# New SBUF homes for the output projection's weights and for the x tiles that meet it

## The chip, the cores and the metric

The kernel runs on one Trainium2 chip, the same program on all 8 cores, each on its own share of the data; no core talks to another. The metric is device time in microseconds (us) of the slowest core. A core has TensorE (PE) for matmuls, VectorE (DVE), ScalarE (ACT), GpSimd (POOL) and SyncE (SP), each with its own instruction stream; streams meet only at semaphores. Data come from HBM by DMA. The SP queue issues the plain loads and stores; the POOL queue issues the loads that also cast float32 weights to bfloat16. SBUF, the on-chip memory, is laid out by hand: every tile has a fixed byte offset per partition, and several tiles share bytes at different times.

## The reference, cut to what matters

One layer of a hybrid decoder trunk, then a final norm:

```python
xn   = rms_norm(x, norm_mix)
b_g, c_g, xc, u = split(xn @ w_in, 4)
v    = c_g * xc
conv_out = b_g * sum(conv_w[k] * v_ext[:, k:k + L] for k in range(3))   # v_ext = past rows, then v
h_t  = lam_bar * h_{t-1} + b_bar u_t                                    # complex, per group
y    = Re(c h_t) + d * u;  z = gelu(y)
ssm_out = z * sigmoid(z @ w_glu + b_glu)
x    = x + concat(conv_out, ssm_out) @ w_out
x    = x + (silu(hn @ w_gate) * (hn @ w_up)) @ w_down                   # hn = rms_norm(x, norm_ffn)
y    = rms_norm(x, norm_final)
```

D is 1024, the feed-forward width 2816. A core holds one prompt of 2048 positions and 16 samples of 8 positions: 2176 positions, 17 tiles of 128. The outputs are y, the last conv rows and the last states.

## The kernel before, in words

**Stages.** PE's order is written out by hand. (1) The 17 x tiles are normed, transposed into `XT`, and projected to u (`UB`). (2) Four channel groups j = 0 to 3 are worked in a staggered loop: projections `cx(j)` and `bm(j)` (L295), the scan's inputs `e_prompt(j)` with the table `BLT` as stationary operand, and `y_out(j)` (L369, L374). Group j's scan is on DVE (`scan_part`, L858 to L892), with one product on POOL (`back`, L1129), and uses the tables `COS[j % 2]` and `SIN[j % 2]`; its short convolution is on ACT and DVE (`tap`, `taps` L844) in `VX[j % 2]`. (3) After group 3: `e_sample` (L335, the last reader of `BLT`), `y_out(3)`, `glu` (L387, 5 chunks with `WGLU`), then `w_out` (L398): 17 tiles of 16 matmuls, each 128x512, with `WOUT` streaming. DVE adds each result to an x tile `X2[t % 8]` (L1068) after one wait for the norm's gains (`LDG2`); ACT and DVE norm it, and from t = 3 on PE transposes tile t - 3 behind each `w_out(t)` (`tr`, L275). (4) `gate_up` (L413) and `down` (L427), whose weights `WGU`, `WD` and whose products `ACT_` reuse all of this memory.

**POOL's queue** is in program order: in its loop over groups `back(i, 0)`, loads of the next `WIN` slots, `back(i, 1)`; after the loop it waits for the last projections out of two `WIN` slots, loads `WGLU` (4 loads), waits for `e_sample`, and loads `WOUT` (8 loads), since those 8 tiles lie on `BLT`:

```python
BLT = T("BLT", 87040, [128, 4, 8, 2, 128], BF16)
WOUT = [T("WOUT%d" % k, 87040 + k * 2048, [128, D], BF16) for k in range(8)]
```

**SP's queue** in that stretch: x tiles 0 and 1 (homes: the tables COS0 and SIN0, free after group 2's scan), x tiles 2 and 3 (COS1 and SIN1, free after group 3's scan), the stores of the states, the gains `G2B`, x tiles 4 to 7 (on `CA3` and `VX`), then per tile a store of the new x and a later reload.

**Memory that matters here.** `COS`/`SIN` 133888 to 150272; `WIN` six slots of 2048 bytes from 162560, `WGLU` on the first two; `BLT` 87040 to 103424; `CA3` 103424 to 112128 (group 3's convolution); `VX0` 103424 to 114304 (last used by group 2). `PJ((m, 4))` is the end of the last matmul of projection block m; `LV(("cm", j, 1))` and `RTP((j, 1))` the last reads of group j's tables; `TPV((2, 0))` and `HAL(("o", 2))` the last reads of `VX0`.

Of the kernel before, what the change touches and what calls it, by code (L numbers as in the profile page):

```python
# [10 lines left out]
BF16 = mybir.dt.bfloat16  # L11
# [5 lines left out]
D = 1024  # L17
# [65 lines left out]
def program(counts, known):  # L83
# [12 lines left out]
    wglu_d = dt_in("wglu", [4, 128, 512])  # L96
    wout_d = dt_in("wout", [8, 128, D])
# [8 lines left out]
    with ExitStack() as st, nc.allow_non_contiguous_dma(reason="small param layouts"):  # L106
# [3 lines left out]
        T = lambda name, off, shape, dt=F32: nc.alloc_sbuf_tensor_at(name, list(shape), dt, offset=base + off)  # L110
# [6 lines left out]
        MIX = [T("MIX%d" % k, 34816 + k * 4352, [128, NPOS], BF16) for k in range(8)]  # L117
        UB = [T("UB%d" % j, 69632 + j * 4352, [128, NPOS], BF16) for j in range(4)]
        BLT = T("BLT", 87040, [128, 4, 8, 2, 128], BF16)
        WOUT = [T("WOUT%d" % k, 87040 + k * 2048, [128, D], BF16) for k in range(8)]  # L120
        VX = [T("VX%d" % i, 103424 + i * 10880, [128, 10, NC_]) for i in range(2)]
        XR = [T("XR%d" % i, o, [128, D]) for i, o in enumerate((103424, 107520, 111616, 115712, 174848, 178944))]
        X2 = [T("X2_%d" % i, 133888 + i * 4096, [128, D]) for i in range(4)]
        X2 += [T("X2_%d" % (4 + i), 103424 + i * 4096, [128, D]) for i in range(4)]
        XN = [T("XN%d" % i, o, [128, D], BF16) for i, o in enumerate((119808, 121856, 158944, 192384))]
        ZR = [T("Z%d" % i, 125184 + i * 4352, [128, 2, 4, NC_], BF16) for i in range(2)]
        IDF = T("IDF", 123904, [128, 2, 128])
# [11 lines left out]
        WGLU = T("WGLU", 162560, [128, 4, 512], BF16)  # L139
# [20 lines left out]
        def mt(name, shape, dt=F32):  # L160
# [45 lines left out]
        LDGLU, LDWO, LDWD = sig("ldglu"), sig("ldwo"), sig("ldwd")  # L206
# [6 lines left out]
        TR, PJ, KTM, EP, ES, YP, GL, WO, GU, DN = (  # L213
            sig(n) for n in ("tr", "pj", "ktm", "ep", "es", "yp", "gl", "wo", "gu", "dn"))
# [11 lines left out]
        PP, MKP, CHP, RTP = (sig(n) for n in ("pp", "mkp", "chp", "rtp"))  # L226
# [33 lines left out]
        def tensor(e):  # L260
# [194 lines left out]
            e.wait_ge(*LDGLU(3))  # L455
            for q in range(5):
                glu(q)
            e.wait_ge(*LDWO(7))
            for t in range(NTILE):
                w_out(t)  # L460
                if t >= 3:
# [281 lines left out]
        def vector(e):  # L743
# [290 lines left out]
            es = PSUM[:, 4:8, 0:128].rearrange("p k (r j b) -> p r j k b", r=2, j=4)  # L1034
# [42 lines left out]
            for f in range(NF):  # L1077
                for q in range(5):
                    lo, hi = CH5[q]
                    b = BK.of["gu", f, q, 1]  # L1080
                    if f == 15 and q == 0:
                        for u in range(12, 16):
                            e.wait_ge(*STX[u % 8](u))
                    e.wait_ge(*GU((f, q, 1)))
                    e.wait_ge(*SLA((f, q)))
                    e.tensor_tensor(out=ACT_[f][:, lo:hi], in0=PSUM[:, b, 0:hi - lo],  # L1086
                                    in1=SIL[(5 * f + q) % 2][:, 0:hi - lo], op=MUL).then_inc(ACV.sem, ACV.up((f, q)))
# [16 lines left out]
        def gpsimd(e):  # L1104
            def load_win(n):
                i, m = n % NWI, W_ORDER[n]
                if n >= NWI:
                    e.wait_ge(*PJ((W_ORDER[n - NWI], 4)))
                e.dma_start(out=WIN[i][:, :, :].rearrange("p k c -> p (k c)"), in_=win_d[m]).then_inc(
                    LDW[i].sem, LDW[i].up(m, 16))  # L1110
# [6 lines left out]

            def load_wd(f):
                e.dma_start(out=WD[f][:, :], in_=wd_d[f]).then_inc(LDWD.sem, LDWD.up(f, 16))

            def unturn(j):
                e.wait_ge(*TBV(("r", j)))
# [3 lines left out]
            def back(j, hk):  # L1126
                sn = SIN[j % 2][:, 2 * hk:2 * hk + 2, :].unsqueeze(1).to_broadcast([128, 2, 2, NCP])
                e.wait_ge(*LV(("sc", j, hk)))
                e.tensor_tensor(out=f4(S3), in0=f4(S1), in1=sn, op=MUL).then_inc(RTP.sem, RTP.up((j, hk)))  # L1129
# [47 lines left out]
            for i in range(4):  # L1177
                back(i, 0)
                if 0 < i < 3:
                    unturn(i + 1)  # L1180
                for n in ((10, 11), (12, 13, 14), (15,), ())[i]:
                    load_win(n)
                back(i, 1)
            e.wait_ge(*PJ((11, 4)))
            e.wait_ge(*PJ((7, 4)))
            for k in range(4):
                e.dma_start(out=WGLU[:, k, :], in_=wglu_d[k]).then_inc(LDGLU.sem, LDGLU.up(k, 16))
            e.wait_ge(*ES("es"))
            for k in range(8):
                e.dma_start(out=WOUT[k][:, :], in_=wout_d[k]).then_inc(LDWO.sem, LDWO.up(k, 16))  # L1190
            e.wait_ge(*YP((3, 7)))
            load_gu(0)
            e.wait_ge(*X1V((11, 1)))
# [3 lines left out]
            e.wait_ge(*STO(0))  # L1197
            e.wait_ge(*TR((1, 14, 1)))
            e.wait_ge(*XNV((1, 16)))
            for t in (9, 10, 11, 16):  # L1200
                e.wait_ge(*STX[t % 8](t))
            for f in range(3):
                load_wd(f)
# [4 lines left out]
        def sync(e):  # L1208
            def load_x(t):
                if t >= 6:  # L1210
                    e.wait_ge(*XNV((0, t - 6)))
                e.dma_start(out=XR[t % 6][:, :], in_=x_d[t * 128:(t + 1) * 128, :]).then_inc(
                    LDX[t % 6].sem, LDX[t % 6].up(("x", t), 16))

            def load_x2(t):
                e.dma_start(out=X2[t % 8][:, :], in_=x_d[t * 128:(t + 1) * 128, :]).then_inc(
                    LDX2[t % 8].sem, LDX2[t % 8].up(t, 16))

            def load_x1(t):
                e.dma_start(out=X1R[t % 4][:, :], in_=x1_s[t * 128:(t + 1) * 128, :]).then_inc(  # L1220
                    LDX1[t % 4].sem, LDX1[t % 4].up(t, 16))

            load_x(0)
            load_x(1)
            e.dma_start(out=G1B[:, :], in_=g1_d.partition_broadcast(128)).then_inc(LDG1.sem, LDG1.up(0, 16))
            load_x(2)
            load_x(3)
            for t in range(4, 8):
                load_x(t)
            e.dma_start(out=PARP[:, :], in_=parb_d[:, NPT:NPB]).then_inc(LDPP.sem, LDPP.up(0, 16))  # L1230
            for t in range(8, NTILE):
                load_x(t)
            e.dma_start(out=H0[:, :, :, :].rearrange("p a b c -> p (a b c)"), in_=h0_d).then_inc(
                LDH0.sem, LDH0.up(0, 16))
            e.dma_start(out=CCH[:, :, :, :].rearrange("p a b c -> p (a b c)"), in_=cch_d).then_inc(
                LDCC.sem, LDCC.up(0, 16))
            e.wait_ge(*LV(("cm", 2, 1)))
            e.wait_ge(*RTP((2, 1)))
            load_x2(0)
            load_x2(1)  # L1240
            e.wait_ge(*LV(("cm", 3, 1)))
            e.wait_ge(*RTP((3, 1)))
            load_x2(2)
            load_x2(3)
            e.wait_ge(*MXV((3, 4)))
            e.wait_ge(*HAL(("o", 3)))
            e.dma_start(out=conv_o, in_=OSC[:, :, :, :].rearrange("p a b c -> p (a b c)")).then_inc(
                STO.sem, STO.up(1, 16))
            e.wait_ge(*LV(("p1", 3, 1)))
            e.dma_start(out=zp_o, in_=ZPO[:, :, :].rearrange("p a b -> p (a b)")).then_inc(STO.sem, STO.up(2, 16))  # L1250
            e.wait_ge(*ZNV("last"))
            e.dma_start(out=zn_o, in_=ZN[:, :, :, :].rearrange("p a b c -> p (a b c)")).then_inc(
                STO.sem, STO.up(0, 16))
            e.dma_start(out=G2B[:, :], in_=g2_d.partition_broadcast(128)).then_inc(LDG2.sem, LDG2.up(0, 16))
            for t in range(4, 8):
                load_x2(t)
            for t in range(NTILE):
                e.wait_ge(*X1V((t, 1)))
                e.dma_start(out=x1_s[t * 128:(t + 1) * 128, :], in_=X2[t % 8][:, :]).then_inc(
                    STX[t % 8].sem, STX[t % 8].up(t, 16))  # L1260
                if t >= 2 and t + 6 < NTILE:
                    e.wait_ge(*STX[(t - 2) % 8](t - 2))
                    e.wait_ge(*XNV((1, t - 2)))
                    load_x2(t + 6)
            e.wait_ge(*TR((1, 15, 1)))
            e.dma_start(out=G3B[:, :], in_=g3_d.partition_broadcast(128)).then_inc(LDG3.sem, LDG3.up(0, 16))
            for t in range(9, NTILE):
                e.wait_ge(*STX[t % 8](t))
            e.wait_ge(*GU((NF - 1, 4, 1)))
            for t in range(3):  # L1270
                load_x1(t)
            for t in range(NTILE):
                if t + 3 < NTILE:
                    if t:
                        e.wait_ge(*YOV(t - 1))
                    load_x1(t + 3)
                e.wait_ge(*YOV(t))
                e.dma_start(out=y_o[t * 128:(t + 1) * 128, :], in_=YO[t % 3][:, :]).then_inc(
                    STY[t % 3].sem, STY[t % 3].up(t, 16))
            for t in range(NTILE - 3, NTILE):  # L1280
                e.wait_ge(*STY[t % 3](t))
            e.wait_ge(*STO(0))
# [95 lines left out]
```

## Time and profile before

| | |
|---|---|
| median of 3 runs | 859.01 us (858.88 to 860.76) |
| the profiled execution, its own time | 860.97 us |
| its span, slowest core (7) | 859.2 us |
| spans of cores 0 to 7 | 852.7, 856.1, 855.7, 855.2, 853.8, 853.0, 857.3, 859.2 us |
| busy on core 7: PE, DVE, ACT, POOL | 758.7, 397.9, 265.4, 105.1 us |
| mean granted TensorE clock, core 7 | 0.965 of full speed |

Times in the trace are us from the span's start. The profiled execution's own time is 1.8 us more than its span, for what lies ahead of the first instruction and behind the last. A granted clock of 1.00 is 2.4 GHz, 0.50 is 1.2 GHz; a figure between them over a stretch is a mixture of the two. All rows are of core 7 unless a group says otherwise.

### The profile page before, as it was taken

Reading aid. Unit: us, or ns where it says so; the run is one execution under the profiler, and the core shown is the slowest. Engines: PE = TensorE matmul, PEld = TensorE weight load, DVE = VectorE, ACT = ScalarE, POOL = GpSimd, SP = SyncE. Lnnn points to the kernel's source line nnn. Section 1 sums busy time; section 2 is a strip of 40 time slices with the busy share of each in tenths; the row PEclk is TensorE's granted clock in tenths of the full one; section 3 lists DMA queues with packets and bytes.
Section 4 is the critical chain, followed back from the end, with each engine's and each line's share of the span. In section 5 each row is a group of like instructions: output and inputs, shape, how many; then the busy total and the mean of one; then the engine's idle time right before and its main releaser. Section 6 shows DMA issues by size and latency. Waiting matters only on the chain.

```text
span 859.2 us, 12856 instructions; the slowest of 8 cores (852.7 to 859.2 us)
## 1 busy us (share of the span) xinstructions
PE 758.7 (88%) x4748; PEld 389.4 (45%) x4748; DVE 397.9 (46%) x556; ACT 265.4 (31%) x492; POOL 105.1 (12%) x108
## 2 busy tenths in 40 slices
PE   0257856899988699989999999999999999999996
PEld 0234423454544245545555555555555544444442
DVE  4897856999994278822112112212211212322232
ACT  4947526154415255421111111111111111111111
POOL 4021193142122000010000000000000000000000
PEclk9988969899998799999999999999999999999998
DMA  9830031020109677642332324242322042233221
GB/s 219 230 109 31 1 49 26 2 39 8 55 2 179 162 239 270 173 85 50 53 60 40 71 37 74 38 74 37 70 41 37 1 138 108 98 125 120 98 74 73
DMA packets 24251, 73.00 MB, mean 85 GB/s; under 512 B 2816, under 2 KB 3712, under 8 KB 24192
## 3 DMA queue, kind: packets, MB, share of 16 engines
q0 software_dynamic: 10368, 24.12, 16.9%
q1 hardware_dynamic: 13536, 47.38, 16.4%
q10 hardware_dynamic: 288, 0.69, 0.4%
q8 instruction: 39, 0.64, 0.3%
q14 instruction: 20, 0.16, 0.1%
HBM read 78.13 MB, written 18.17 MB: 112 GB/s over the span
## 4 chain that ended last, share of the span: by engine, by line
PE 74%; DVE 9%; issue 6%; DMA 5%; ACT 3%; POOL 3%; DVEq 0%; ACTq 0%; SPq 0%; POOLq 0%
PE PSUM L413 38%; PE PSUM L427 19%; PE PSUM L398 7%; PE PSUM L295 7%; DMA WOUT<-wout 3%; PE PSUM L275 1%; DMA XR<-x 1%; DVE S L873 1%; ACT JNK L478 1%; DVE XN L789 1%; POOL CLP L1158 1%; DVE S L861 1%; DVE S L878 1%; DVE CA L844 1%; PE PSUM L369 1%
## 5 line engine op out<-in xcount | busy, mean ns | idle before, releaser
L413 PE MATMUL PSUM<-XT,WGU 128*128 128x436 bf16 (+1 forms) x1760 | 325.6, 348 | 2.4 <-ACT SIL L730 2.4
L413 PEld LDWEIGHTS PSUM<-XT,WGU 128*128 128x128 bf16 x1760 | 172.3, 98 | 154.8 <-issue 4.5
L1086 DVE TENSOR_TENSOR ACT<-PSUM,SIL 128x436 bf16<-128x436 f32 (+1 forms) x110 | 67.1, 611 | 254.7 <-PE PSUM L413 253.1
L427 PE MATMUL PSUM<-WD,ACT 128*128 128x512 bf16 x748 | 161.6, 379 | 1.0 <-DVE ACT L1086 1.0
L295 PE MATMUL PSUM<-XT,WIN 128*128 128x436 bf16 (+1 forms) x640 | 129.5, 363 | 22.8 <-ACT XC L542 9.3
L730 ACT ACTIVATE SIL<-PSUM 128x436 f32<-128x436 f32 (+1 forms) x110 | 58.6, 534 | 260.7 <-PE PSUM L413 260.6
L427 PEld LDWEIGHTS PSUM<-WD,ACT 128*128 128x128 bf16 x748 | 73.1, 98 | 89.5 <-issue 1.4
L295 PEld LDWEIGHTS PSUM<-XT,WIN 128*128 128x128 bf16 x640 | 63.5, 102 | 85.9 <-issue 38.2
L275 PE MATMUL PSUM<-IDB,XN 128*128 128x128 bf16 x272 | 25.4, 249 | 52.8 <-DVE XN L789 47.9
L398 PE MATMUL PSUM<-WOUT,MIX 128*128 128x512 bf16 x272 | 63.8, 391 | 7.7 <-DMA WOUT<-wout 7.7
L1096 DVE TENSOR_TENSOR X1R<-PSUM,X1R 128x512 f32<-128x512 f32 x34 | 23.5, 691 | 84.1 <-PE PSUM L427 84.1
L478 ACT ACTIVATE JNK<-X1R 128x1024 bf16<-128x1024 f32 x17 | 18.0, 1058 | 138.4 <-DVE X1R L1096 138.4
L1115 POOL DMA_DIRECT2D WGU<-wgu x22 | 11.6, 529 | 348.6 <-PE PSUM L413 260.2
L275 PEld LDWEIGHTS PSUM<-IDB,XN 128*128 128x128 bf16 x272 | 20.6, 111 | 60.0 <-issue 56.0
L398 PEld LDWEIGHTS PSUM<-WOUT,MIX 128*128 128x128 bf16 x272 | 26.6, 100 | 39.1 <-issue 12.0
L1068 DVE TENSOR_TENSOR X<-PSUM,X 128x512 f32<-128x512 f32 x34 | 23.4, 688 | 22.8 <-PE PSUM L398 22.8
L478 ACT ACTIVATE XN<-X 128x1024 bf16<-128x1024 f32 x17 | 18.0, 1058 | 43.2 <-DVE X L1068 41.3
L1129 POOL TENSOR_TENSOR S<-S,SIN 128x1024 f32<-128x1024 f32 x8 | 19.9, 2483 | 91.9 <-DVE S L873 91.9
L789 DVE SCALAR_TENSOR_TENSOR XN<-XR,RS,G1B 128x1024 bf16<-128x1024 f32 x17 | 25.1, 1527 | 1.2 <-DVE RS L779 1.0
L369 PE MATMUL PSUM<-UB,KT 128*128 128x272 bf16 x144 | 22.8, 286 | 2.0 <-DVE ZPO L892 1.4
L495 ACT CAST XT<-PSUM 128x512 bf16<-128x512 f32 x43 | 22.9, 583 | 4.8 <-PE PSUM L275 4.7
L779 DVE RECIPROCAL RS<-RS 128x1 f32<-128x1 f32 (+2 forms) x41 | 6.6, 160 | 38.0 <-ACT RS L483 38.0
(143 smaller groups left out, 580.5 us busy)
## 6 DMA issues: line engine op xcount, KB each, us to landing
WGU<-wgu POOLq DMA_DIRECT2D x22, 512.0 KB, 6.3
XR<-x SPq DMA_DIRECT2D x17, 512.0 KB, 8.9
X<-x SPq DMA_DIRECT2D x17, 512.0 KB, 5.0
x_s<-X SPq DMA_DIRECT2D x17, 512.0 KB, 3.0
X1R<-x_s SPq DMA_DIRECT2D x17, 512.0 KB, 4.0
y<-YO SPq DMA_DIRECT2D x17, 512.0 KB, 2.9
WD<-wd POOLq DMA_DIRECT2D x22, 256.0 KB, 7.0
WIN<-win POOLq DMA_DIRECT2D x16, 256.0 KB, 7.4
```

What stands on the lines that cost most here:

```text
L275: mm = e.matmul(PSUM[:, b, kk * 128:(kk + 1) * 128], lhsT=XN[i][:, k * 128:(k + 1) * 128], rhs=IDB[:, :], start=True, stop=True)
L295: mm = e.matmul(PSUM[:, b, 0:hi - lo], lhsT=WIN[i][:, k, :], rhs=XT[:, k, lo:hi], start=(k == 0), stop=(k == 7))
L369: e.matmul(PSUM[:, b, 0:NC_], lhsT=KT[:, j, tau, :], rhs=UB[j][:, (s - tau) * NC_:(s - tau + 1) * NC_], start=(tau == 0), stop=False, skip ...
L398: mm = e.matmul(PSUM[:, b, :], lhsT=MIX[k][:, t * 128:(t + 1) * 128], rhs=WOUT[k][:, half * 512:(half + 1) * 512], start=(k == 0), stop=(k ...
L413: mm = e.matmul(PSUM[:, b, 0:hi - lo], lhsT=WGU[f % 3][:, gi, k, :], rhs=XT[:, k, lo:hi], start=(k == 0), stop=(k == 7))
L427: mm = e.matmul(PSUM[:, b, :], lhsT=ACT_[f][:, t * 128:(t + 1) * 128], rhs=WD[f][:, half * 512:(half + 1) * 512], start=(f == 0), stop=(f ...
L478: e.activation(out=junk, in_=x, func=AF.Square, accum_out=SS[ci][:, t:t + 1]).then_inc(SQ.sem, SQ.up((ci, t)))
L730: e.activation(out=SIL[n % 2][:, 0:hi - lo], in_=PSUM[:, b, 0:hi - lo], func=AF.Silu).then_inc(SLA.sem, SLA.up((f, q)))
L789: e.scalar_tensor_tensor(out=XN[u % 4][:, :], in0=XR[u % 6][:, :], scalar=RS[0][:, u:u + 1], in1=G1B[:, :], op0=MUL, op1=MUL).then_inc(XNV ...
L1068: e.tensor_tensor(out=xs, in0=PSUM[:, b, :], in1=xs, op=ADD).then_inc(X1V.sem, X1V.up((t, half)))
L1086: e.tensor_tensor(out=ACT_[f][:, lo:hi], in0=PSUM[:, b, 0:hi - lo], in1=SIL[(5 * f + q) % 2][:, 0:hi - lo], op=MUL).then_inc(ACV.sem, ACV. ...
L1096: e.tensor_tensor(out=xs, in0=PSUM[:, b, :], in1=xs, op=ADD).then_inc(Y1V.sem, Y1V.up((t, half)))
```

## The change

`WOUT` leaves the bytes of `BLT`. Its tiles 0 to 3 go to the 8 KB of COS0 and SIN0, tiles 4, 5 and 6 to the `WIN` slots 4, 5 and 2, and tile 7 to the end of `VX0`, behind `CA3`. The x tiles 0 and 1 go to COS1 and SIN1, tiles 2 to 5 to the bytes of `BLT`, tiles 6 and 7 to `CA3`. POOL issues `WOUT` 4, 5, 0 to 3 and 7 at the end of its loop's third pass (behind `back(2, 1)`), and `WOUT` 6 and the four `WGLU` loads in the fourth pass, between `back(3, 0)` and `back(3, 1)`. SP issues no x tile after group 2's scan, x tiles 0 and 1 after group 3's scan, and tiles 2 to 7 behind the gains. Two later waits for stores are rearranged, because `ACT_` and `WD` lie on other x tiles than before: DVE now waits at f = 12 in place of 15 for six tiles' stores, POOL for the stores of tiles 9 and 16 alone. PE waits for `LDWO(6)`, the load issued last.

```diff
-        WOUT = [T("WOUT%d" % k, 87040 + k * 2048, [128, D], BF16) for k in range(8)]
+        WOUT = [T("WOUT%d" % k, o, [128, D], BF16) for k, o in enumerate(
+            (133888, 135936, 137984, 140032, 162560 + 4 * 2048, 162560 + 5 * 2048, 162560 + 2 * 2048, 112128))]
-        X2 = [T("X2_%d" % i, 133888 + i * 4096, [128, D]) for i in range(4)]
-        X2 += [T("X2_%d" % (4 + i), 103424 + i * 4096, [128, D]) for i in range(4)]
+        X2 = [T("X2_%d" % i, o, [128, D]) for i, o in enumerate(
+            (142080, 146176, 87040, 91136, 95232, 99328, 103424, 107520))]
...
-            e.wait_ge(*LDWO(7))
+            e.wait_ge(*LDWO(6))
...
-                    if f == 15 and q == 0:
-                        for u in range(12, 16):
+                    if f == 12 and q == 0:
+                        for u in range(10, 16):
                             e.wait_ge(*STX[u % 8](u))
...
+            def load_wout(k):
+                e.dma_start(out=WOUT[k][:, :], in_=wout_d[k]).then_inc(LDWO.sem, LDWO.up(k, 16))
...
                 for n in ((10, 11), (12, 13, 14), (15,), ())[i]:
                     load_win(n)
+                if i == 3:
+                    e.wait_ge(*PJ((2, 4)))
+                    load_wout(6)
+                    e.wait_ge(*PJ((11, 4)))
+                    e.wait_ge(*PJ((7, 4)))
+                    for k in range(4):
+                        e.dma_start(out=WGLU[:, k, :], in_=wglu_d[k]).then_inc(LDGLU.sem, LDGLU.up(k, 16))
                 back(i, 1)
-            e.wait_ge(*PJ((11, 4)))
-            e.wait_ge(*PJ((7, 4)))
-            for k in range(4):
-                e.dma_start(out=WGLU[:, k, :], in_=wglu_d[k]).then_inc(LDGLU.sem, LDGLU.up(k, 16))
-            e.wait_ge(*ES("es"))
-            for k in range(8):
-                e.dma_start(out=WOUT[k][:, :], in_=wout_d[k]).then_inc(LDWO.sem, LDWO.up(k, 16))
+                if i == 2:
+                    e.wait_ge(*PJ((6, 4)))
+                    load_wout(4)
+                    e.wait_ge(*PJ((1, 4)))
+                    load_wout(5)
+                    e.wait_ge(*LV(("cm", 2, 1)))
+                    e.wait_ge(*RTP((2, 1)))
+                    for k in range(4):
+                        load_wout(k)
+                    e.wait_ge(*HAL(("o", 2)))
+                    e.wait_ge(*TPV((2, 0)))
+                    load_wout(7)
...
-            for t in (9, 10, 11, 16):
+            for t in (9, 16):
                 e.wait_ge(*STX[t % 8](t))
...
-            e.wait_ge(*LV(("cm", 2, 1)))
-            e.wait_ge(*RTP((2, 1)))
+            e.wait_ge(*LV(("cm", 3, 1)))
+            e.wait_ge(*RTP((3, 1)))
             load_x2(0)
             load_x2(1)
-            e.wait_ge(*LV(("cm", 3, 1)))
-            e.wait_ge(*RTP((3, 1)))
-            load_x2(2)
-            load_x2(3)
...
-            for t in range(4, 8):
+            for t in range(2, 8):
                 load_x2(t)
```

## Rows read from the trace of the kernel before

**Rows 1.** Chain of work that ended last: start us, us, what

```profile
263.36 28.59 DMA WOUT<-wout
292.30 16.81 PE PSUM L398 x64
...
309.56 3.45 PE PSUM L398 x16
```

**Rows 2.** Timeline of PE: start us, us, instructions, [idle before, releaser]

```profile
229.74 7.51 PE L295 MATMUL PSUM<-XT,WIN 128*128 128x436 bf16 x40 [0.81 <-DVE CA L844]
...
260.53 0.39 PE L369 MATMUL PSUM<-UB,KT 128*128 128x272 bf16 x1 [1.37 <-DVE ZPO L892]
...
269.67 14.88 PE L387 MATMUL PSUM<-MIX,WGLU 128*128 128x436 bf16 x80
292.30 7.96 PE L398 MATMUL PSUM<-WOUT,MIX 128*128 128x512 bf16 x23 [7.75 <-DMA WOUT<-wout]
```

**Rows 3.** Stretches: length, PE, PEld, DVE, ACT, POOL busy; granted clock, DMA share, GB/s

```profile
269.70:284.60 14.90, 14.85 (x84) 7.70 (x80) 5.28 (x16) 13.00 (x21) 0.53 (x1) 1.00 1.02 215
284.60:292.30 7.70, 0.00 (x1) 0.04 (x2) 1.26 (x4) 0.62 (x1) 0.00 (x0) 0.71 1.05 235
292.30:296.00 3.70, 3.70 (x9) 1.28 (x10) 0.03 (x1) 0.00 (x0) 0.00 (x0) 0.50 0.29 56
...
309.00:359.00 50.00, 50.00 (x311) 25.79 (x310) 41.84 (x65) 25.08 (x52) 1.05 (x2) 1.00 0.78 240
```

**Rows 4.** Core 0, then core 2: L398 by form, busy, mean ns, idle before it

```profile
L398 PE MATMUL PSUM<-WOUT,MIX 128*128 128x512 bf16 x88 | 21.6, 408 | 6.3 <-DMA WOUT<-wout 6.3
...
L398 PE MATMUL PSUM<-WOUT,MIX 128*128 128x512 bf16 x74 | 18.8, 417 | 9.1 <-DMA WOUT<-wout 9.1
```

**Rows 5.** Timeline of POOL, groups 2 and 3 and what follows

```profile
237.92 2.35 POOL L1129 TENSOR_TENSOR S<-S,SIN 128x1024 f32<-128x1024 f32 x1 [16.29 <-DVE S L873]
254.88 2.35 POOL L1129 TENSOR_TENSOR S<-S,SIN 128x1024 f32<-128x1024 f32 x1 [14.61 <-DVE S L873]
257.17 2.18 POOL L1187 DMA_DIRECT2D WGLU<-wglu  x4
259.73 4.23 POOL L1190 DMA_DIRECT2D WOUT<-wout  x8 [0.38 <-issue]
```

**Rows 6.** Timeline of SP's queue, the x tiles ahead of the output stage

```profile
222.86 36.38 SPq L1216 DMA_DIRECT2D X<-x  x4
...
265.29 3.05 SPq L1216 DMA_DIRECT2D X<-x  x4
```

**Rows 7.** DMA issues of the stretch 256 to 300: count, KB each, median us to landing

```profile
X<-x SPq DMA_DIRECT2D x6, 512.0 KB, 18.0
...
G2B<-g SPq DMA_DIRECT2D x1, 512.0 KB, 14.0
```

**Rows 8.** Timeline of DVE from group 2's convolution to the output stage's first add

```profile
226.90 2.47 DVE L844 SCALAR_TENSOR_TENSOR CA<-VX,PARA,CA 128x2176 f32<-128x2176 f32 x1
...
272.96 1.65 DVE L1058 TENSOR_TENSOR MIX<-MIX,GT 128x436 bf16<-128x436 bf16 x4 [8.69 <-PE PSUM L387]
...
295.98 0.69 DVE L1068 TENSOR_TENSOR X<-PSUM,X 128x512 f32<-128x512 f32 x1 [9.99 <-PE PSUM L398]
```

**Rows 9.** Timeline of all engines in group 2: POOL's work beside DVE's

```profile
209.25 2.66 POOL L1123 TENSOR_TENSOR SIN<-SIN,COS 128x1024 f32<-128x1024 f32 x1 [1.83 <-DVE COS L815]
...
209.63 2.30 DVE L892 TENSOR_TENSOR ZPO<-S,S 128x2 f32<-128x2 f32 x1
...
211.86 0.68 DVE L889 TENSOR_TENSOR Z<-S,S 128x510 bf16<-128x510 f32 x1
211.86 0.60 POOL L1109 DMA_DIRECT2D WIN<-win  x1
212.46 0.15 DVE L892 TENSOR_TENSOR ZPO<-S,S 128x2 f32<-128x2 f32 x1
```

**Rows 10.** DMA issues of the stretch 160 to 256: count, KB each, median us to landing

```profile
WIN<-win POOLq DMA_DIRECT2D x4, 256.0 KB, 5.5
```

## The prediction, made before the changed kernel ran

> **What bounds the kernel now.** I read the chain of waits first. A reader is to see that it runs through PE nearly everywhere from the output stage on, and that just ahead of that stage one link is a transfer: the last load of `WOUT`, 28.59 us from issue to PE's release at 292.30 [rows 1]. The timeline of PE says what this costs: `glu` begins at 269.67 and runs 14.88 us without a gap, to 284.55; the first `w_out` matmul begins at 292.30, after 7.75 us of idle time that a DMA ended [rows 2]. The other cores show the same wait, 6.3 us on core 0 and 9.1 us on core 2 at the ends, the other six between [rows 4].
>
> The stretches by granted clock come next. In `glu` the clock is 1.00 (2.4 GHz). It falls during the idle gap (0.71 on average), and the first 3.7 us of `w_out` are granted 0.50, which is 1.2 GHz [rows 3]. So the gap is paid twice: the first 64 matmuls (four tiles) take 16.81 us, where a later tile of 16 takes 3.45 us and four would take 13.80 [rows 1]. That is 3.01 us more.
>
> Last I read what else is due when `glu` ends. DVE had idled 9.99 us when its first add began at 295.98, and what ended that wait was PE, not a load: DVE was free at 285.99, and the gains and x tile 0 were no later than PE's result [rows 8]. The DMA engines were full from before `glu` to 292 (share 1.02 and 1.05, 215 and 235 GB/s) [rows 3].
>
> **The change, part by part.**
>
> *Where the weights' loads go.* Before, POOL issued `WGLU` from 257.17 and `WOUT` from 259.73, twelve issues in 2.18 + 4.23 = 6.41 us, 0.53 to 0.55 us each [rows 5]. Now seven issues stand between `back(2, 1)` and `back(3, 0)`. POOL sat idle there for 16.29 us ahead of 237.92, so from 221.63 on [rows 5]. Of the gates on those seven, the projections of blocks 6 and 1 lie a group back; group 2's tables were free at 222.86, when SP's old wait for the same two events let go [rows 6]; and `TPV((2, 0))`, the tap that ends at 226.90 + 2.47 = 229.37, is the last [rows 8]. The seventh issue therefore ends at about 229.9, and `back(3, 0)` keeps 8.0 us of slack. Five issues stand between `back(3, 0)`, which ends at 240.27, and `back(3, 1)` at 254.88 [rows 5]. Their gate `PJ((2, 4))` is past at 229.74 + 7.51 = 237.25 [rows 2], so they are out by about 243.0, 11.9 us ahead of the product behind them. Queued behind both groups are the products for group 3's scan: DVE waits for these, and PE's `y_out(3)`, held until 260.53, waits for DVE [rows 2]. With these slacks nothing there moves: 0 us.
>
> *When the weights land.* The last `WOUT` load is now issued at about 240.8. With the longest landing seen before, 28.6 us with full engines [rows 1], it is in at 269.4, some 15 us before `glu` ends; with the 5.5 us of the `WIN` loads issued in that calm stretch [rows 10] it is in at 246. `WGLU` is issued some 14 us earlier than before. So PE goes from `glu` straight into `w_out` at 284.55: -7.75 us. Having no idle gap, it keeps 2.4 GHz: -3.01 us.
>
> *Do POOL's issues hold DVE up, or DVE the issues?* The stretch 222 to 260 is one in which DVE hardly rests. POOL's arithmetic does hold DVE: a two-column `ZPO` add took 2.30 us beside POOL's table product, and 0.15 us without [rows 9]. A DMA issue did not: the `WIN` issue at 211.86 lay beside a DVE add with two SBUF inputs, and they took 0.60 and 0.68 us [rows 9]. Bounds: below, nothing; above, every one of the twelve issues holds DVE for its whole length, 6.41 us on the scan's path. I take nothing, since the row at 211.86 is the very case.
>
> The Trainium skill, SBUF — State Buffer, section "SBUF: two separate sides", states a rule that speaks against the new place: a DMA issued from GpSimd has its descriptors written by GpSimd, which certain VectorE instructions lock out of the port the two share, so that the transfer waits for VectorE. By that rule, were all of DVE's work here of that kind, the loads would move only once DVE rests, and the sum would be +7.1 us (worked out below, without the rule) in place of -10.8 us. The four `WIN` loads, which landed in 5.5 us beside a busy DVE, disagree with it for the DVE instructions of these groups.
>
> *x tiles.* SP drops a wait at 222.86, behind which it had only x loads; tiles 0 and 1 take the place of the two issues that ended at 259.24 [rows 6], tiles 2 to 7 follow the gains from 265.29, six issues in about 4.6 us by 3.05 for four [rows 6]. DVE wants the gains and tile 0 when `w_out`'s first half ends, 284.55 + 1.73 = 286.3, and a further tile every 3.45 us. Before, the x tiles of this stretch landed in 18.0 us and the gains in 14.0 [rows 7], which gives 277 and 279. The traffic is lighter now: eight tiles of 0.52 MB, the gains, the states' stores and the first `WGU` are some 5.6 MB, 26 us at the poorer of the full rates, 215 GB/s [rows 3]: even the last byte is in by 284.5. Cost 0; bounds are nothing, and the rival below.
>
> *Other edits.* POOL's wait for stores 9 and 16 is a part of the old one. DVE's wait at f = 12 is for stores of the `w_out` stage, with twelve of the 22 `gate_up` blocks between: covered by them, 0. After four tiles the stage runs as before: its loads, stores and the next weights are tied to its own tiles, and all begin 10.8 us sooner.
>
> **Sum.** -7.75 - 3.01 = -10.76 us. The profiled execution's span of 859.2 becomes 848.4, its own time of 860.97 becomes 850.2. The median of the runs shown is 859.01, 1.96 us under the profiled time; the same saving gives 848.25, and I predict 848.3 us. Core 7 stays the slowest: core 6, 1.9 us shorter, waits between 6.3 and 9.1 us too.
>
> **The rivals.**
>
> *The clock is not given back* (PE falls to 1.2 GHz at the stage's start for another reason). Only the idle time goes: 859.01 - 7.75 = 851.3. Against it: the clock was 1.00 through `glu`, and the fall lies in the gap [rows 3]. 0.06.
>
> *POOL's issues hold DVE.* 848.3 + 6.4 = 854.7 at the most. Against it is the row at 211.86 [rows 9]; for it, only that POOL's other work does so. 0.04.
>
> *The x tiles become the wait*: slower. The place is DVE's first add; PE can fill eight PSUM banks, four tiles or 13.8 us, before it needs one. The gain is gone when tiles and gains land between 286.3 + 10.8 = 297 (no slack used) and 309 (all of it): 5.6 MB from 258.4 on at under 145 or under 110 GB/s. At half of 215 GB/s they land at 310.5; PE then loses between 12.2 and 24.2 us, and the time is 860 to 872. The 215 and 235 GB/s of [rows 3], with more in flight, speak against it. 0.03.
>
> *The loads wait for DVE to rest*, also slower. DVE's first long rest is the 8.69 us before 272.96, from 264.27 on [rows 8]. If all twelve loads moved only then, 7.1 us later than the old start at 257.17, `w_out` would start at 299.4: 866.1 us. This is the Trainium skill's rule named above, in SBUF — State Buffer. 0.02.
>
> *The change does not do what it says*: some load keeps PE until 292 and the time stays at 859. It needs a landing of over 50 us for `WOUT` 6. 0.01.
>
> **How the numbers follow.** The forecast keeps 0.84. About 0.2% (1.7 us) is what a measurement of this kernel can tell from no change. Faster are the forecast and the first two rivals: 0.94; same, the last: 0.01; slower, the other two: 0.05. The range goes from 846.0 (a core with core 2's 9.1 us of wait setting the end: 859.01 - 12.1 = 846.9, and a little for spread) to 852.5 (the clock rival, and a microsecond of held DVE). What it leaves out, 0.10 of rivals and the forecast's tails, is under 2 in 10.
>
> **What would show it.** After: no idle time that `WOUT` ends; `w_out` begins some 0.1 us behind `glu`'s last matmul; granted clock 1.00 through both; the first 64 matmuls in about 13.8 us; `WOUT` issued from 222 to 241 with landings under 15 us; `back(3, 0)` and `back(3, 1)` at 237.9 and 254.9 as before; DVE's first add ended by PE at about 286.3; from there to the end every stretch as long as before. The prediction is wrong if DVE's first add waits for a DMA, if `y_out(3)` begins later than 260.5, or if PE pauses in the first four tiles.

## The result and the profile after

The changed kernel takes 849.62 us (median of 4 runs, 847.96 to 850.13) against 859.49 us (858.88 to 860.76; median of 4) for the kernel before, measured with it: a ratio of 0.9883, 95% interval 0.9869 to 0.9896, so 8.9 to 11.3 us less. Predicted were 848.3 us. The profiled execution is the shortest of the four, 847.96 us with a span of 846.2 on core 6; the spans of its cores are 844.7 to 846.2, where they were 852.7 to 859.2.

The chain of waits of the changed kernel (core 6; start us, us, what) has no transfer between `glu` and the output stage, and the first 64 `w_out` matmuls take 13.81 us where [rows 1] has 16.81:

```profile
269.09 14.81 PE PSUM L388 x80
283.91 13.81 PE PSUM L399 x64
297.72 0.45 PE PSUM L276 x8
298.17 3.45 PE PSUM L399 x16
```

Against [rows 2], the timeline of PE: `y_out(3)` is still released by group 3's scan, and `w_out` has no bracket of idle time.

```profile
258.54 0.38 PE L370 MATMUL PSUM<-UB,KT 128*128 128x272 bf16 x1 [1.09 <-DVE ZPO L893]
...
269.03 14.88 PE L388 MATMUL PSUM<-MIX,WGLU 128*128 128x436 bf16 x80
283.74 13.98 PE L399 MATMUL PSUM<-WOUT,MIX 128*128 128x512 bf16 x64
```

The stretches, columns as in [rows 3]: `glu`, the first 3.7 us of `w_out` (0.50 before), and 50 us of the stage. The first line is the start of `y_out(3)`, to which an experiment below comes back.

```profile
258.50:264.00 5.50, 5.46 (x45) 1.82 (x46) 3.36 (x14) 1.49 (x4) 0.00 (x0) 0.50 0.78 256
269.10:283.70 14.60, 14.60 (x80) 7.76 (x81) 5.28 (x16) 12.73 (x21) 0.60 (x1) 1.00 0.92 249
283.80:287.50 3.70, 3.70 (x19) 1.70 (x18) 1.99 (x6) 0.77 (x2) 0.00 (x0) 1.00 0.00 0
298.00:348.00 50.00, 50.00 (x306) 25.63 (x304) 42.03 (x65) 25.02 (x52) 1.05 (x2) 1.00 0.80 246
```

The page's group of L399, for [rows 4], has no idle time at all:

```profile
L399 PE MATMUL PSUM<-WOUT,MIX 128*128 128x512 bf16 x272 | 61.0, 379 | 0.0
```

POOL's timeline, for [rows 5]. The two products for group 3's scan still wait for DVE, after 7.48 and 11.95 us with nothing to do; so the twelve issues ahead of them delay nothing.

```profile
219.59 1.12 POOL L1123 DMA_DIRECT2D WOUT<-wout  x2
221.32 2.11 POOL L1123 DMA_DIRECT2D WOUT<-wout  x4 [0.61 <-DVE S L879]
227.91 0.53 POOL L1123 DMA_DIRECT2D WOUT<-wout  x1 [4.48 <-DVE CA L845]
235.93 2.35 POOL L1133 TENSOR_TENSOR S<-S,SIN 128x1024 f32<-128x1024 f32 x1 [7.48 <-DVE S L874]
238.23 0.59 POOL L1123 DMA_DIRECT2D WOUT<-wout  x1
238.81 2.12 POOL L1193 DMA_DIRECT2D WGLU<-wglu  x4
252.89 2.35 POOL L1133 TENSOR_TENSOR S<-S,SIN 128x1024 f32<-128x1024 f32 x1 [11.95 <-DVE S L874]
```

The `WOUT` loads' times from issue to landing; the longest was 28.59 us in [rows 1]:

```profile
DMA to landing us min/median/max: 4.8/7.1/11.0
```

The timeline of SP's queue, for [rows 6]: two x tiles behind group 3's scan, six behind the gains.

```profile
256.45 0.80 SPq L1232 DMA_DIRECT2D X<-x  x2
...
263.63 4.22 SPq L1232 DMA_DIRECT2D X<-x  x6
```

The DMA issues of the stretch 256 to 300, columns as in [rows 7]: the gains landed in 6.8 us, not 14.0, and the x tiles in 9.6 in place of 18.0 (the median of ten, two of them later reloads), without twelve weight loads beside them.

```profile
X<-x SPq DMA_DIRECT2D x10, 512.0 KB, 9.6
...
G2B<-g SPq DMA_DIRECT2D x1, 512.0 KB, 6.8
```

And DVE, for [rows 8]: a convolution tap with two SBUF inputs, beside `WOUT` issues, takes its 2.47 us as before; the first add comes 0.40 us after DVE is free, and what it waited for is PE.

```profile
220.65 2.47 DVE L845 SCALAR_TENSOR_TENSOR CA<-VX,PARA,CA 128x2176 f32<-128x2176 f32 x1
...
272.32 1.65 DVE L1059 TENSOR_TENSOR MIX<-MIX,GT 128x436 bf16<-128x436 bf16 x4 [10.04 <-PE PSUM L388]
...
285.74 0.69 DVE L1069 TENSOR_TENSOR X<-PSUM,X 128x512 f32<-128x512 f32 x1 [0.40 <-PE PSUM L399]
```

**All eight cores.** One core is not the kernel, so here is the same reading of PE's timeline for every core: the gap is the start of `w_out` less the end of `glu`; the four tiles are the start of the first transpose less the start of `w_out`.

| core | gap before | four tiles before | four tiles after | `y_out(3)` before | `y_out(3)` after |
|---|---|---|---|---|---|
| 0 | 6.26 | 15.91 | 13.82 | 9.51 | 10.51 |
| 1 | 8.50 | 16.27 | 13.81 | 9.13 | 10.42 |
| 2 | 9.06 | 15.98 | 13.60 | 9.45 | 10.37 |
| 3 | 7.60 | 15.84 | 13.81 | 10.38 | 10.50 |
| 4 | 7.35 | 15.10 | 13.59 | 9.36 | 9.43 |
| 5 | 7.48 | 15.11 | 13.82 | 9.13 | 10.40 |
| 6 | 7.76 | 16.58 | 13.82 | 9.07 | 10.49 |
| 7 | 7.75 | 16.64 | 13.81 | 9.14 | 9.05 |
| mean | 7.72 | 15.93 | 13.76 | 9.40 | 10.15 |

After, the gap is 0.06 us or less on every core. Gap and clock come to 7.72 + 15.93 - 13.76 = 9.9 us on the mean core, and the mean of the eight spans fell by as much, from 855.4 to 845.4. `y_out(3)`, which the change doesn't touch, differs by 0.75 us in this pair, and the start of the fourth group by about as much the other way (its last projection began at 244.6 before and 243.8 after, means of eight).

One sentence on the experiments' numbers: they ran on three chips, where some cores lost TensorE clock for long stretches in most executions of every kernel, the old one too, so kernels are compared below by the spans of the cores whose mean granted clock was 0.962 or more.

| kernel | such cores | mean span, us | standard error | against |
|---|---|---|---|---|
| before | 132 | 855.32 | 0.14 | |
| changed | 94 | 845.89 | 0.13 | -9.43 before |
| e1: gap filled | 54 | 852.96 | 0.19 | -2.36 before |
| e2: homes only | 46 | 855.03 | 0.38 | -0.29 before |
| e6: x tiles after `glu` | 48 | 846.60 | 0.24 | -8.72 before |
| e3: loads split | 20 | 845.73 | 0.24 | -0.16 changed |
| e4: late gains | 48 | 846.31 | 0.19 | +0.42 changed |
| e5: clock kept | 70 | 844.42 | 0.17 | -1.47 changed |

The errors take the cores of an execution as independent, which they are only in part. Kernels of different chips are pooled here; taken against the kernel before on the same chip alone, no difference to it moves by more than 0.5 us. e1, e2, e5 and e6 ran twice, and their cores are pooled; the changed kernel itself ran twice beside them, and its cores in all its runs are pooled:

> The changed kernel itself, on the same chip as the experiments: 849 to 850 us against 859.5; the spread of y_out(3) between cores (9.1 or 10.4 us) again, in some other assignment, if it is a matter of when the clock falls and rises.

> The changed kernel, for the comparison with e5b_keep_clock and e4_late_gains: spans of about 845.8 us on cores with an undisturbed clock.

### The profile page after: what moved, and what is told of

Its sections match the earlier page's. It is cut to its first block, busy times and chain, and to the rows that moved or that the text cites. A ratio compares the mean times of both kernels' runs of the same rounds, so it can differ in the third digit from the quotient of the medians.

```text
span 846.2 us, 12860 instructions; the slowest of 8 cores (844.7 to 846.2 us)
## 1 busy us (share of the span) xinstructions
PE 756.5 (89%) x4748; PEld 389.0 (46%) x4748; DVE 398.0 (47%) x556; ACT 265.1 (31%) x492; POOL 105.2 (12%) x108
## 4 chain that ended last, share of the span: by engine, by line
PE 77%; DVE 10%; issue 5%; ACT 4%; DMA 1%; POOL 1%; DVEq 0%; ACTq 0%; SPq 0%; POOLq 0%
PE PSUM L414 38%; PE PSUM L428 19%; PE PSUM L296 7%; PE PSUM L399 7%; PE PSUM L388 2%; PE PSUM L276 2%; ACT JNK L479 2%; DVE XN L790 1%; PE PSUM L370 1%; DVE S L874 1%; DMA XR<-x 1%; DVE S L879 1%; PE PSUM L375 1%; POOL CLP L1162 1%; DVE Z L890 1%
## 5 line engine op out<-in xcount | busy, mean ns | idle before, releaser
L399 PE MATMUL PSUM<-WOUT,MIX 128*128 128x512 bf16 x272 | 61.0, 379 | 0.0
L399 PEld LDWEIGHTS PSUM<-WOUT,MIX 128*128 128x128 bf16 x272 | 26.1, 98 | 28.9
```

The costliest lines, as they stand in the source:

```text
L399: mm = e.matmul(PSUM[:, b, :], lhsT=MIX[k][:, t * 128:(t + 1) * 128], rhs=WOUT[k][:, half * 512:(half + 1) * 512], start=(k == 0), stop=(k ...
```

## The experiments

**e1: the clock's share alone.** The kernel before, with PE kept busy in the gap; `WOUT` lands as late as ever.

```diff
                         e.wait_ge(*w)
+                    if t == 0 and half == 0:
+                        for r in range(32):
+                            e.matmul(PSUM[:, b, :], lhsT=MIX[0][:, 0:128], rhs=MIX[0][:, 0:512], start=True, stop=True)
+                        e.wait_ge(*LDWO(7))
...
-            e.wait_ge(*LDWO(7))
```

> The kernel before, with 32 extra matmuls of 128x512 on PE between glu and w_out (their results are overwritten); the WOUT loads stay where they were. They keep PE busy for 32 x 0.216 = 6.9 us of the gap of 6.3 to 9.1 us. Theory (the gap is paid twice, and 2 to 3 us of it are the clock): w_out still starts when WOUT lands, near 290 to 292 us, but at 2.4 GHz; the first 64 matmuls take 13.8 us, not 15.1 to 16.8, and the kernel gets 2 to 3 us shorter, about 856.5 to 857.5 against 859.5. Rival (the low clock at the stage's start has another cause than the gap, such as the full DMA engines): the first 64 still take about 16 us and the time stays at 859.5.

> The same kernel as e1_fill_gap, for a time from a chip whose other cores and kernels show no lost clock: 856.5 to 857.5 us by the theory that 2 to 3 us of the gap's price are the clock, 859.5 by the rival.

Core 4 of the second run, timeline of PE: after 32 extra matmuls PE waits 0.40 us for `WOUT`, and the stage starts at 289.78, late as before.

```profile
282.31 7.07 PE L399 MATMUL PSUM<-MIX 128*128 128x512 bf16 x32
289.78 13.97 PE L402 MATMUL PSUM<-WOUT,MIX 128*128 128x512 bf16 x64 [0.40 <-DMA WOUT<-wout]
```

The same core's stretches, the fill and the stage's first 3.7 us: 1.00 in both.

```profile
282.50:289.70 7.20, 6.88 (x32) 2.94 (x30) 1.27 (x4) 0.63 (x2) 0.00 (x0) 1.00 1.04 210
289.80:293.50 3.70, 3.70 (x18) 1.69 (x19) 0.70 (x2) 0.00 (x0) 0.00 (x0) 1.00 0.14 29
```

The spans are 2.36 us (standard error 0.23) shorter than before: work that computes nothing makes the kernel faster. On all eight cores of this execution the first four tiles take 13.8 us, where the mean before was 15.93. So the clock's share of the price is real: 2.1 us by these tiles, 2.4 by the spans. The two are not quite the same, since on four of the six cores that count here PE did not wait at all after the fill, so that the end of the fill, and not the landing of `WOUT`, set the start of the stage there. That the DMA engines were full (1.04) while the clock stayed at 1.00 excludes the rival.

**e2: the homes alone.** The changed kernel's memory, with all loads of `WGLU` and `WOUT` issued behind POOL's loop and no wait for `e_sample`.

```diff
                 for n in ((10, 11), (12, 13, 14), (15,), ())[i]:
                     load_win(n)
-                if i == 3:
-                    e.wait_ge(*PJ((2, 4)))
-                    load_wout(6)
...
                 back(i, 1)
-                if i == 2:
...
+            for k in range(4):
+                e.dma_start(out=WGLU[:, k, :], in_=wglu_d[k]).then_inc(LDGLU.sem, LDGLU.up(k, 16))
...
+            load_wout(4)
...
+            load_wout(6)
```

> The changed kernel's homes for WOUT and the x tiles, but all WGLU and WOUT loads issued by POOL behind its loop, as before, with no wait for e_sample. Theory (what counts is that the loads are out of the way of the x tiles, by being issued some 20 to 35 us sooner): the loads start at 257, at most 0.4 us sooner than before, compete with eight x tiles rather than six, and PE waits at w_out for 7 to 11 us again; 858.5 to 862 us. Rival (the wait for e_sample was what held the loads): most of the gain stays, 849.6 to 852.

> The same kernel as e2_homes_only, for more cores with an undisturbed clock: spans of 853 to 857 us, 8 to 11 us longer than the changed kernel, if the time at which the loads are issued is what counts.

Core 1 of the second run, timeline of POOL: the loads are issued as late as before.

```profile
255.39 2.18 POOL L1191 DMA_DIRECT2D WGLU<-wglu  x4
257.53 4.26 POOL L1123 DMA_DIRECT2D WOUT<-wout  x8
```

And of PE, the start of `w_out`:

```profile
292.76 3.50 PE L399 MATMUL PSUM<-WOUT,MIX 128*128 128x512 bf16 x8 [9.30 <-DMA WOUT<-wout]
```

The wait is back, 9.30 us on this core and 4.6 to 9.8 on the six that count, and the spans are those of before (-0.29, standard error 0.41). The new homes by themselves are worth nothing that shows; they are what permits the early issue, and that is worth all of it. The rival, that the wait for `e_sample` held the loads, falls.

**e6: the other way round.** The kernel before, homes and late issue included, with x tiles 4 to 7 out of the weights' way.

```diff
+            e.wait_ge(*GL((4, 3)))
             for t in range(4, 8):
                 load_x2(t)
```

> The kernel before, with the SP queue holding x tiles 4 to 7 until glu's last matmul; WOUT stays on the bytes of BLT and is loaded as late as before. Theory (the wait for WOUT is shared bandwidth: some 7 MB in flight from 257 to 292): 2.1 MB less at 215 to 235 GB/s bring WOUT in 9 us sooner, at about 283; the gap of 7.7 us vanishes or nearly so, and x tiles 4 to 7 land by 295, ahead of their use at 300; 849 to 851.5 us. Rival (the loads of POOL's queue go at their own pace, 28 us for eight, whatever else moves): 859.5 us. Second rival (the x tiles become late in turn): between, with DVE's add of tile 4 ended by a DMA.

> The same kernel as e6_x_after_glu, for a time: 849 to 852 us if the wait for WOUT was bandwidth shared with x tiles 4 to 7, 859.5 if the loads of POOL's queue go at their own pace.

Core 4 of the second run, the `WOUT` loads' times to landing: the longest is 21.0 us in place of 28.6.

```profile
DMA to landing us min/median/max: 9.7/17.4/21.0
```

The timeline of PE there: `w_out` follows `glu`, which ended at 271.44 + 14.88 = 286.32, at once.

```profile
286.43 9.87 PE L398 MATMUL PSUM<-WOUT,MIX 128*128 128x512 bf16 x45
```

And of DVE, its two adds for x tile 4, the first that was held back: no wait for a load.

```profile
303.18 0.68 DVE L1068 TENSOR_TENSOR X<-PSUM,X 128x512 f32<-128x512 f32 x1
304.41 0.69 DVE L1068 TENSOR_TENSOR X<-PSUM,X 128x512 f32<-128x512 f32 x1 [0.55 <-PE PSUM L398]
```

One wait in SP's queue gives 8.72 us of the 9.43. So the old wait was, nearly all of it, bandwidth shared with loads that nobody needed yet. A part of what is missing is that some cores still wait: on core 0 of that run `w_out` begins 1.1 us behind `glu`, on the mean of its eight cores 0.3 us. The rest is not explained.

**e3: do POOL's issues cost anything?** Each `WOUT` load in two halves, 16 issues in place of 8.

```diff
-                e.dma_start(out=WOUT[k][:, :], in_=wout_d[k]).then_inc(LDWO.sem, LDWO.up(k, 16))
+                for h in range(2):
+                    hs = slice(h * 512, (h + 1) * 512)
+                    e.dma_start(out=WOUT[k][:, hs], in_=wout_d[k][:, hs]).then_inc(LDWO.sem, LDWO.up((k, h), 16))
```

> The changed kernel with each of the eight WOUT loads issued as two halves of 512 columns: 16 issues by POOL between the scan's products in place of 8, the same bytes. Theory (an issue beside a busy DVE costs neither engine anything, and 8.0 and 11.9 us of slack stand behind the two groups): POOL is busy some 4.3 us longer, back(3, 0) and back(3, 1) begin as before, and the time stays that of the changed kernel, 849 to 850.5. Rival (issues hold DVE for their length): 4 us more in the scan, 853.5; y_out(3) begins that much later.

Core 2, timeline of POOL: twelve issues run from 219.43 to 225.84 beside a DVE that does not rest, and both products still wait for DVE (6.95 and 11.42 us).

```profile
219.43 6.41 POOL L1125 DMA_DIRECT2D WOUT<-wout  x12
227.75 1.06 POOL L1125 DMA_DIRECT2D WOUT<-wout  x2 [1.92 <-DVE CA L845]
235.77 2.35 POOL L1135 TENSOR_TENSOR S<-S,SIN 128x1024 f32<-128x1024 f32 x1 [6.95 <-DVE S L874]
...
252.72 2.34 POOL L1135 TENSOR_TENSOR S<-S,SIN 128x1024 f32<-128x1024 f32 x1 [11.42 <-DVE S L874]
```

The span is the changed kernel's (-0.16, standard error 0.27). The rival's 4 us are excluded.

**e4: how late may the gains and x tiles be?** The changed kernel, SP holding them until `glu` is done.

```diff
+            e.wait_ge(*GL((4, 3)))
             e.dma_start(out=G2B[:, :], in_=g2_d.partition_broadcast(128)).then_inc(LDG2.sem, LDG2.up(0, 16))
```

> The changed kernel with SP holding the gains and x tiles 2 to 7 until glu's last matmul, near 284; they then land some 7 to 15 us later, and DVE's first add, due at 285.7, waits for the gains until about 292. Theory (eight PSUM banks, four tiles, stand between PE and a late add): PE runs on to the transpose of tile 0 at 297.6, which is 1.7 us late, and then on DVE's backlog never again; about 1.7 us longer than the changed kernel, with no more than 2 us of idle time on PE. Rival (lateness is passed on in full): 6 us longer.

Core 7, timeline of DVE: its first adds wait 5.95 us for the gains, and x tile 0 is normed at 294.18 + 1.28 = 295.46.

```profile
289.62 2.48 DVE L1069 TENSOR_TENSOR X<-PSUM,X 128x512 f32<-128x512 f32 x4 [5.95 <-DMA G2B<-g]
...
294.18 1.28 DVE L796 SCALAR_TENSOR_TENSOR XN<-X,RS,G2B 128x1024 bf16<-128x1024 f32 x1
```

The timeline of PE there: no pause, from its 64 matmuls to the first transpose.

```profile
282.06 13.98 PE L399 MATMUL PSUM<-WOUT,MIX 128*128 128x512 bf16 x64
295.87 0.61 PE L276 MATMUL PSUM<-IDB,XN 128*128 128x128 bf16 x8
```

The expectation missed by size: +0.42 us (standard error 0.23) against 1.7 expected. On the eight cores of this execution the gains landed in 4.3 to 7.1 us, DVE waited 3.2 to 6.0 us for them, and PE paused on none. So on five of the cores the lateness came near the 6 us that were forecast (5.0 to 6.0), and what the expectation had wrong is its price: the first transpose, which it put 1.7 us late, came on time. On core 7 tile 0 was normed only 0.4 us before it. That up to 6 us of waiting are absorbed is shown; where they would no longer be was not reached, but on core 7 the first transpose would have had to wait after some 0.4 us more.

**e5: a version that is faster still.** Before and after, PE comes to `y_out(3)` at a granted clock of about 0.50. The changed kernel with 16 extra matmuls spread over `e_sample`, into the bank that `y_out(3)` uses first:

```diff
                     for ri in range(2):
+                        for r in range(2):
+                            e.matmul(PSUM[:, bd, :], lhsT=XT[:, 0, 0:128], rhs=XT[:, 0, 0:512], start=True, stop=True)
                         col = (ri * 4 + j) * 16
...
             def y_out(j, ring):
                 z = ZR[j % 2]
+                b0 = next(ring)
+                for w in BK.turn(b0, ("y", j, 0), GEL, (j, 0)):
+                    e.wait_ge(*w)
+                if j == 3:
+                    e_sample(b0)
...
```

> The changed kernel with 16 extra matmuls of 128x512 spread over e_sample, two ahead of each of its eight blocks (their results are overwritten). Before and after, the granted clock falls to 0.50 in e_sample, with its 16-column matmuls and the wait for group 3's scan behind it, and y_out(3) begins at 1.2 GHz: it took 9.1 to 10.5 us, where y_out(2) took 8.0 without its waits. Theory (what PE does in the stretch ahead of y_out(3) sets its clock): with PE busy up to the start of y_out(3) it runs at 2.4 GHz and takes about 8.2 us; 1 to 2 us shorter than the changed kernel, 847.5 to 848.7. Rival (the fill delays e_sample past the end of group 3's scan, or the clock falls anyway): 849.6 or up to 2 us more.

> The same kernel as e5_keep_clock, beside the changed kernel on the same chip: 1.5 us shorter than the changed kernel on cores with an undisturbed clock, y_out(3) in 7.8 us on every core.

Core 4 of the first run, stretches: `e_sample` and the start of `y_out(3)`, both at 1.00.

```profile
251.50:258.10 6.60, 6.60 (x273) 3.00 (x272) 6.01 (x9) 0.00 (x0) 2.35 (x1) 1.00 0.20 47
258.10:263.60 5.50, 5.50 (x83) 2.66 (x73) 3.51 (x14) 2.16 (x6) 0.00 (x0) 1.00 0.50 185
```

`y_out(3)` takes 7.8 us on every core that counts, where the changed kernel takes 9.1 to 10.5, and the span is 1.47 us shorter (standard error 0.22), 10.9 us under the kernel before. Its only execution in which all eight cores count took 848.78 us; the changed kernel's only one beside the experiments, on another of the three chips, took 848.98. So the gain is shown on the mean core, and not on the slowest of eight.

## Why the prediction was right, and where it was not

- **The wait for `WOUT`.** Predicted -7.75 us; the gap was 7.72 us on the mean core and is gone. Right. e2 and e6 give its cause: late issue into DMA engines shared with x tiles. Nothing later took its place.
- **The clock.** The mechanism was right (e1). The term was mis-sized: "-3.01 us" was read on core 7, which had the longest first four tiles of the eight; the mean core lost 15.93 - 13.76 = 2.2 us, and e1 measured 2.1 by its tiles and 2.4 by its spans. With 2.2 the sum is -9.9, and 849.1 us by the prediction's own median, 849.6 by the one measured with the change; -9.87 was measured.
- **POOL's queue.** Slacks of 8.0 and 11.9 us were predicted, 7.48 and 11.95 are in the trace: 0 us, as said. e3 shows that even eight more issues cost nothing.
- **The last weight's landing.** Forecast to be "under 15" us each: 4.8 to 11.0 on core 6, and at most 11.1 on any core.
- **Issues beside DVE.** Taken at nothing between bounds of 0 and 6.41 us; right (e3). The rival priced at 866 us, that the loads wait for VectorE to rest, did not come: they landed in 4.8 to 11.0 us beside a VectorE that did not rest. The Trainium skill, in SBUF — State Buffer, "SBUF: two separate sides", names a float32 copy from SBUF to SBUF as an instruction that keeps GpSimd from writing the descriptors. No such copy runs on VectorE in this stretch, so no run here tests the rule on it.
- **x tiles and gains.** Hidden, as predicted, with more room: the gains took 6.8 us to land, where 14.0 was carried over from the crowded stretch. The rival that they become the wait was priced with a slack of none to some 12 us (297 to 309); e4 shows that a wait of up to 6.0 us is absorbed.
- **Core 7 stays the slowest: wrong.** It was core 6 in the profiled execution, and other cores in other ones. In e2, e4 and the rest, `y_out(3)` takes 9.1 us on some cores and 10.4 on others whatever the homes are, and e5 shows that this is the clock; which core is granted it sooner is not settled.

## What to carry to other kernels

A wait for a load is priced with what the engine loses after it: read the granted clock behind the gap, and on all cores, not on the slowest. When a load is late, look at what shares the DMA engines with it and is not yet needed; holding that back (one wait, e6) can be worth nearly as much as a new memory plan. The new homes paid here only by the earlier issue that they permit.

## What the runs showed of the hardware

A load that casts float32 to bfloat16 cost here about twice the DMA time of a plain one for each byte that lands. In the stretch 256 to 300 of e2 (core 1, second run) the queue that casts took 0.471 x 44 / 3.15 = 6.6 us of all 16 engines per MB, the plain one 0.399 x 44 / 5.20 = 3.4 us:

```profile
q0 software_dynamic: 1872, 3.15, 47.1%
q1 hardware_dynamic: 1760, 5.20, 39.9%
```

Counted by the bytes read, which are twice those landed for a cast, the two are alike (3.3 and 3.4). That the bytes read are the cause is not shown: all casting loads go through POOL's queue, all plain ones through SP's, and the packets of the two differ in size. And useless matmuls made two kernels faster, e1 by 2.4 and e5 by 1.5 us, each time because the matmuls behind them ran at 2.4 GHz (granted clock 1.00) and no longer at 1.2 (0.50).
